# Hybrid encoder step on eight cores: attention accumulators are copied to SBUF by ScalarE and VectorE before the normalization reads them

## The chip, the cores and the metric

The kernel runs on all 8 cores of one Trainium2 chip, every core with the same program on its own share of the data. The metric is the device time of the slowest core in microseconds (us). The engines are named as in the profile: PE is TensorE's matmul, PEld its weight load, DVE is VectorE, ACT is ScalarE, POOL is GpSimd, SP is SyncE. Each engine works through its own instructions in the order in which the program emits them; semaphores order the engines among each other.

## The reference

One layer of a streaming encoder. A combined projection gives a pooling group, q, k and v. Mixer A is a trailing mean with a small linear map. Mixer B is differential attention, cut here to what the change touches:

```
logits = (q . k2) * ATT_SCALE + bias         # 2 maps per head, 64 dims each
a      = softmax(logits, axis=-1)
wts    = a[:, :, 0] - lam * a[:, :, 1]
o      = wts @ v
o      = rmsnorm(o, g_subln, 1e-5) * (1 - lambda_init)
```

The outputs of both mixers go through an output projection, a residual, a SwiGLU block (inner width 5632) and a final norm. There are 8 heads; a prompt of 4 streams with 2048 frames and 16 decode streams with 64 new frames each against a cache of 2064 rows.

## The kernel before

Each core owns 1024 prompt rows of one stream and two decode streams (128 rows). The stages follow one another: bias tables; norm and transpose of the input; projection and pooling mixer; attention, head by head; output projection; norm; SwiGLU in 11 groups; final norm and store.

**One head** of the attention stage (loop at line 782) starts with the projections for q, k and v (`proj_T`, `proj_tok`, matmul lines 650 and 680), which take the PSUM banks 0 to 7 in turn and wait on `qkv_free`, set to the last PE and DVE instruction of the head before (line 1025). Then come two query blocks of 512 columns, B = 0 and B = 1 (line 957). A block has 13 or 17 key tiles, times two maps. For each, `stageA` emits the score matmul (line 985) into one of three rotating banks and the exponential on ACT (with a bias add on DVE for the near tiles), and `stageB`, two steps behind, emits two matmuls: PT times V (line 1001) into accumulator bank 0 or 1, and PT times ones (line 1003), the softmax denominator, into bank 2 or 3. Every second step `pull` emits one piece of the decode streams' attention (`sample_gen`), whose accumulator is bank 4.

**After the last step of a block** `post_process` (line 749) is emitted. On DVE it takes the reciprocal of D0 (bank 2), multiplies O0 (bank 0) by it, the same for D1 and O1 (banks 3 and 1), and combines the two with lambda. On ACT it then emits a square of the result, which waits for the combination. The four accumulator banks count as free after the second multiply. The rest, `part2` (a matmul that sums the squares, line 770, then Ln and Exp on ACT, and a last multiply on DVE), is deferred: for B = 0 to step 10 of the next block, for B = 1 to right behind the block, ahead of the next head's projections.

So the emission order on ACT is: last exponentials of block 0, the square of `post_process`, first exponentials of block 1. On PE: last accumulating matmuls of block 0, three score matmuls of block 1, then the first accumulating matmul of block 1, which waits for its exponential (`te`) and for the banks (`acc[m_].free`, line 1000). `part2`'s matmul waits for the square (line 769).

Each operation on DVE and ACT first waits for the operation before it on its own engine (the wrapper in line 224). All of them carry line 226 in the profile, so groups are told apart by their tiles: `post_t` and `post_r` are the SBUF tiles of `post_process`, `pt` the exponentials of the prompt, `pts` those of the decode streams. Both users of `post_t` and `post_r`, `post_process` and `sample_gen`, take the two buffers in turn.

Of the kernel before, what the change touches and what calls it, by code (L numbers as in the profile page):

```python
# [6 lines left out]
F32 = mybir.dt.float32  # L7
BF16 = mybir.dt.bfloat16
AF = mybir.ActivationFunctionType
ALU = mybir.AluOpType  # L10
# [152 lines left out]
def build_program(dbg=None, stop_after=None, nheads=8):  # L163
# [41 lines left out]
    def newsem(name):  # L205
        nsem[0] += 1
        return nc.alloc_semaphore(name)

    PE = Eng(nc.tensor, newsem("s_pe"), False)
    ACT = Eng(nc.scalar, newsem("s_act"), True)  # L210
    DVE = Eng(nc.vector, newsem("s_dve"), True)
# [17 lines left out]
    nv, ns, ng = _Px(DVE), _Px(ACT), _Px(POOL)  # L229
# [27 lines left out]
    mem = Mem()  # L257
# [8 lines left out]
    cols = mem.alloc("cols", [128, 160], F32)  # L266
    C_NEGLAM, C_GCOL, C_EPS, C_SEPS, C_PSC, C_CFAR, C_FB, C_SSQ = 0, 1, 2, 3, 4, 12, 20, 28
# [20 lines left out]
    with nc.allow_non_contiguous_dma(reason="tiny param loads"):  # L288
        ds_misc.inc(nc.sync.dma_start(out=cols[:, C_PSC:C_PSC + 8],
                                      in_=pool_scale.ap().rearrange("(c p) -> p c", p=128)))  # L290
        ds_misc.inc(nc.sync.dma_start(out=cols[:, C_GCOL:C_GCOL + 1],
                                      in_=gsub.ap().rearrange("(p o) -> p o", o=1)))
    ds_misc.inc(nc.sync.dma_start(out=lamv[:].rearrange("p a b -> p (a b)"),
                                  in_=lam_in.ap().rearrange("a b -> (a b)").partition_broadcast(128)))
# [36 lines left out]
    for h in range(8):  # L331
        rb = rsb[h % 2]
        evs = []
        for c0 in range(0, LTOT, 512):
            n = min(512, LTOT - c0)
            bk = pring0.next()
# [4 lines left out]
            te = DVE(nv.tensor_copy(out=rb[:, c0:c0 + n], in_=bk.f32[:, 0:n]))  # L341
# [16 lines left out]
    bk = pring0.next()  # L358
# [8 lines left out]
    te = DVE(nv.tensor_copy(out=stateT[:].rearrange("p s c r -> p (s c r)"), in_=bk.f32[:, 0:256]))  # L367
# [132 lines left out]
    for j in range(8):  # L500
# [5 lines left out]
        for (c0, n, kind) in ((0, 512, 0), (512, 512, 1), (C_HALO, 144, 2)):  # L506
            bk = ringU.next()
# [6 lines left out]
            if kind < 2:  # L514
                te = ACT(ns.copy(out=u[:, 16 + c0:16 + c0 + 512], in_=bk.f32[:, 0:512]))
                evs.append(te)
            else:
                evs.append(ACT(ns.copy(out=u[:, 0:16], in_=bk.f32[:, 0:16])))
                uv = u[:, 1040:1200].rearrange("p (s c) -> p s c", c=80)
                te = ACT(ns.copy(out=uv[:, :, 16:80],  # L520
                                        in_=bk.f32[:, 16:144].rearrange("p (s c) -> p s c", c=64)))
# [4 lines left out]
        bk = ringU.next()  # L526
        PE.wait(evs, bk.free)
        for i3, a in enumerate((1024, 1104, 1184)):
# [3 lines left out]
        te = DVE(nv.tensor_copy(out=pst[j % 2][:, :], in_=bk.f32[0:16, 0:384]))  # L532
# [3 lines left out]
            out=p_o_v[:, :, j * 128:(j + 1) * 128], in_=pst[j % 2][:, :].rearrange("r (g n) -> r g n", n=128)))  # L536
        a_cur = u
        DVE.wait(evs)
        for st in range(g + 1):
# [4 lines left out]
                                                op=ALU.add))  # L544
# [4 lines left out]
                                                 in1=u[:, 16:UW], op0=ALU.mult, op1=ALU.subtract))  # L549
# [4 lines left out]
        if cc == 1:  # L554
            for dc in range(2):
                ch = 2 * g + dc
                for (src0, n, dst0) in ((16, 512, 0), (528, 512, 512), (1056, 64, 1024), (1136, 64, 1088)):
                    bk = ringU.next()
                    PE.wait(pb_ready, t_wp, bk.free)
                    for c2 in range(2):  # L560
# [4 lines left out]
                    te = ACT(ns.activation(out=abT[:, ch, dst0:dst0 + n], in_=bk.f32[:, 0:n], func=AF.Copy,  # L565
                                                  scale=cols[:, C_PSC + ch:C_PSC + ch + 1]))
# [48 lines left out]
    post_t = [mem.alloc(f"post_t{i}", [128, 512], F32) for i in range(2)]  # L615
    post_r = [mem.alloc(f"post_r{i}", [128, 512], F32) for i in range(2)]
    post_free = [[], []]
    post_i = [0]
    t1 = DVE(nv.memset(Qbd[0][:], 0.0))
    t2 = DVE(nv.memset(Qbd[1][:], 0.0))  # L620
# [111 lines left out]
    def softmax_unit(bk, nk, p0, kind, barg, pt_ap, s_tok):  # L732
        src = bk
        if kind == "far":
            ACT.wait(s_tok)
            return ACT(ns.activation(out=pt_ap, in_=src, func=AF.Exp, bias=barg, scale=ATT_SCALE)), None
        ti = tmpn_i[0] % 2
        tmpn_i[0] += 1
        n = src.shape[-1]
        tm = tmpn[ti][p0:p0 + nk, 0:n]  # L740
        DVE.wait(s_tok, tmpn_free[ti])
        td = DVE(nv.scalar_tensor_tensor(out=tm, in0=src, scalar=ATT_SCALE, in1=barg,
                                                op0=ALU.mult, op1=ALU.add))
        ACT.wait(td)
        te = ACT(ns.activation(out=pt_ap, in_=tm, func=AF.Exp))
        tmpn_free[ti] = [te]
        return te, td

    def post_process(O0, O1, D0, D1, n, h, dst_ap, pv_tok, acc_banks):
        pi = post_i[0] % 2  # L750
        post_i[0] += 1
        t0 = post_t[pi][:, 0:n]
        r = post_r[pi][:, 0:n]
        DVE.wait(pv_tok, post_free[pi])
        DVE(nv.reciprocal(out=r, in_=D0))
        tb = DVE(nv.tensor_tensor(out=t0, in0=O0, in1=r, op=ALU.mult))
        DVE(nv.reciprocal(out=r, in_=D1))
        tb2 = DVE(nv.tensor_tensor(out=r, in0=O1, in1=r, op=ALU.mult))
        for b_ in acc_banks:
            b_.free = [tb, tb2]  # L760
        tc_ = DVE(nv.scalar_tensor_tensor(out=t0, in0=r, scalar=cols[:, C_NEGLAM:C_NEGLAM + 1], in1=t0,
                                          op0=ALU.mult, op1=ALU.add))
        sqb = post_r[pi][:, 0:n].bitcast(BF16)[:, 0:n]
        ACT.wait(tc_)
        tsq = ACT(ns.activation(out=sqb, in_=t0, func=AF.Square))

        def part2():
            bk = ringS.next()
            PE.wait(tsq, bk.free)
            tk = PE.mark(nc.tensor.matmul(bk.f32[:, 0:n], lhsT=ones_b[:, :], rhs=sqb, start=True, stop=True))  # L770
            ACT.wait(tk)
            tl = ACT(ns.activation(out=r, in_=bk.f32[:, 0:n], func=AF.Ln, bias=cols[:, C_SEPS:C_SEPS + 1]))
            bk.free = [tl]
            te = ACT(ns.activation(out=r, in_=r, func=AF.Exp, scale=-0.5))
            DVE.wait(te)
            tf = DVE(nv.scalar_tensor_tensor(out=dst_ap, in0=t0, scalar=cols[:, C_GCOL:C_GCOL + 1], in1=r,
                                             op0=ALU.mult, op1=ALU.mult))
            post_free[pi] = [tf]
            abT_b_done.append(tf)
        return part2  # L780

    for h in range(nheads):
# [5 lines left out]
        for m_ in range(2):  # L788
            ds_b.inc(nc.sync.dma_start(out=bs15[:, m_, :], in_=bass.AP(rscr, rb + 655, [[LTOT - 1, 128], [1, 64]])))
            ds_b.inc(nc.sync.dma_start(out=bs16[:, m_, :], in_=bass.AP(rscr, rb + 527, [[LTOT - 1, 16], [1, 64]])))  # L790
            for s_ in range(2):
                ds_b.inc(nc.sync.dma_start(out=bsn[64 * s_:64 * s_ + 64, m_, :],
                                           in_=bass.AP(rscr, rb + 511, [[LTOT - 1, 64], [1, 64]])))
# [9 lines left out]
        for s in range(2):  # L803
            cs = cslots[s]
            POOL.wait(cs["free"])
            for (src, dst) in ((ck_v, cs["ktm"]), (cv_v, cs["vc"])):
                cs["ds"].inc(ng.dma_start(out=dst[:, 0:16, :],
                                                 in_=src[s, 0:2048, h, :].rearrange("(t p) d -> p t d", p=128)))
# [16 lines left out]
        def sample_gen():  # L825
            nonlocal pts_free
            for s in range(2):
# [7 lines left out]
                for g3 in range(3):  # L835
                    bk = ringS.next()
                    PE.wait(cs["ready"], bk.free)
                    if g3 < 2:
# [3 lines left out]
                        n = 1024  # L842
                    else:
                        tk = nc.tensor.transpose(bk.bf[:, 0:16], cs["ktm"][0:16, 16, :], ident_b[0:16, 0:16])
                        n = 16
                    tk = PE.mark(tk)
                    DVE.wait(tk)
                    te = DVE(nv.tensor_copy(out=cs["kcT"][:, g3 * 1024:g3 * 1024 + n], in_=bk.bf[:, 0:n]))
# [4 lines left out]
                for (c0, ncnt) in ((0, 4), (4, 4), (8, 4), (12, 3)):  # L853
                    bk = ringS.next()
                    PE.wait(t_kcT, t_qbd, bk.free)
                    for i in range(ncnt):
# [6 lines left out]
                    te = ACT(ns.activation(out=PTs[:, c0:c0 + ncnt, :].rearrange("p a b -> p (a b)"),  # L863
                                           in_=bk.f32[:, 0:ncnt * 128], func=AF.Exp,
                                           bias=cols[:, C_CFAR + h:C_CFAR + h + 1], scale=ATT_SCALE))
# [3 lines left out]
                bk = ringS.next()  # L869
# [10 lines left out]
                for (pa, nk_, col0, bt, slot) in ((0, 128, 0, bs15, 15), (0, 16, 128, bs16, 16), (p0, 64, 256, bsn, 17)):  # L880
                    te, td = softmax_unit(bk.f32[pa:pa + nk_, col0:col0 + 128], nk_, pa, "near",
                                          bt[pa:pa + nk_, :, :].rearrange("p a b -> p (a b)"),
                                          PTs[pa:pa + nk_, slot, :], tk)
# [6 lines left out]
                for which in range(2):  # L890
# [16 lines left out]
                    if which == 0:  # L907
# [3 lines left out]
                cs["free"] = [tk_pv]  # L911
                qbd_free[s] = [tk_pv]
                yield
                pi = post_i[0] % 2
                post_i[0] += 1
                t0 = post_t[pi][:, 0:128]
                r = post_r[pi][:, 0:128]
                DVE.wait(tk_pv, post_free[pi])
                DVE(nv.reciprocal(out=r, in_=SAcc.f32[:, 128:256]))
                tb = DVE(nv.tensor_tensor(out=t0, in0=SAcc.f32[:, 0:128], in1=r, op=ALU.mult))  # L920
                SAcc.free = [tb]
                tc_ = DVE(nv.scalar_tensor_tensor(out=t0[:, 0:64], in0=t0[:, 64:128],
                                                  scalar=cols[:, C_NEGLAM:C_NEGLAM + 1], in1=t0[:, 0:64],
                                                  op0=ALU.mult, op1=ALU.add))
                sqb = post_r[pi][:, 0:64].bitcast(BF16)[:, 0:64]
                ACT.wait(tc_)
                tsq = ACT(ns.activation(out=sqb, in_=t0[:, 0:64], func=AF.Square))
                yield
                bk = ringS.next()
# [3 lines left out]
                tl = ACT(ns.activation(out=r[:, 0:64], in_=bk.f32[:, 0:64], func=AF.Ln,  # L933
                                       bias=cols[:, C_SEPS:C_SEPS + 1]))
                bk.free = [tl]
                te = ACT(ns.activation(out=r[:, 0:64], in_=r[:, 0:64], func=AF.Exp, scale=-0.5))
                yield
                DVE.wait(te)
                tf = DVE(nv.scalar_tensor_tensor(out=abT[:, 8 + h, 1024 + 64 * s:1088 + 64 * s], in0=t0[:, 0:64],
                                                 scalar=cols[:, C_GCOL:C_GCOL + 1], in1=r[:, 0:64],  # L940
                                                 op0=ALU.mult, op1=ALU.mult))
                post_free[pi] = [tf]
                abT_b_done.append(tf)
                yield

        filler = sample_gen()

        def pull(n=1):
# [106 lines left out]
    for cb in range(4):  # L1055
        sl = wo[cb % 2]
        for tt in range(9):
            bk = ringF.next()
# [7 lines left out]
            te = DVE(nv.tensor_tensor(out=hv, in0=bk.f32[:, :], in1=hv, op=ALU.add))  # L1066
# [210 lines left out]
```

How the kernel before makes its waits and increments, by code:

```python
    def wait(self, *toks):  # L98
        for sem, v in _flat(toks):
            if self.seen.get(sem, 0) >= v:
                continue
            self.raw.wait_ge(sem, v)
            self.seen[sem] = v
# [1 line left out]
    def mark(self, inst):  # L105
        self.cnt += 1
        inst.then_inc(self.sem, 1)
        return (self.sem, self.cnt)
# [13 lines left out]
    def inc(self, inst):  # L122
        self.n += 1
        inst.then_inc(self.sem, 16)
        return (self.sem, 16 * self.n)
```

## Time and profile before

| what | value |
|---|---|
| two runs | 2964.99 and 3202.11 us, median 3083.55 us |
| profiled execution | 2965.02 us |
| its span, slowest core (core 3) | 2963.5 us |
| spans of the eight cores | 2939.5 to 2963.5 us |
| mean granted TensorE clock | 0.902 to 0.903 on every core |
| busy: PE, DVE, ACT, POOL | 2301.9, 938.9, 694.1, 187.3 us |

The profiled execution agrees with the lower of the two runs; the median lies half way between two executions that are 8% apart. The span is the time from the first to the last instruction of the core, 1.5 us less than the execution's time. Busy time of an engine is a sum over all stages; what a wait costs is read from the stage in which it lies.

### The profile page before, as it was taken

To read this page: it belongs to the slowest core of one execution; us is meant where nothing else is said; L and a number is where in the kernel's file an instruction comes from. 1 tells how busy PE (TensorE), PEld (TensorE's weight loads), DVE (VectorE), ACT (ScalarE), POOL (GpSimd) and SP (SyncE) were. 2 spreads that over 40 slices of the span, in tenths; PEclk is the share of its full clock that TensorE was granted. 3 is DMA by queue.
4 is the path that set the end of the run, shared out by engine and by line. 5 is a ranking of instruction groups with operands and counts; after the bars stand their busy time and mean duration, and the time that the engine had idled before them with its cause. 6 is when DMAs were issued, how large, how long until landed. Compare 5 with 4: busy or idle time off the path is not lost.

```text
span 2963.5 us, 39901 instructions; the slowest of 8 cores (2939.5 to 2963.5 us)
## 1 busy us (share of the span) xinstructions
PE 2301.9 (78%) x14616; PEld 1182.1 (40%) x14616; DVE 938.9 (32%) x1291; ACT 694.1 (23%) x1166; POOL 187.3 (6%) x251
## 2 busy tenths in 40 slices
PE   7323787777777777777784593699999999999994
PEld 3222352534344343435251242354455444544441
DVE  3342323232323232323323013113432343223436
ACT  0241215252434334343434003100000000000002
POOL 0001010101010101010000000100000000000000
PEclk9999897888787888889887796799999999999997
DMA  2436370505141422414131630953543534534403
GB/s 104 146 142 68 32 96 9 83 9 77 15 66 25 56 36 40 52 31 54 28 42 41 162 53 0 126 73 58 81 63 58 84 59 63 80 57 69 75 1 142
DMA packets 279526, 189.37 MB, mean 64 GB/s; under 512 B 142921, under 2 KB 261449, under 8 KB 273383
## 3 DMA queue, kind: packets, MB, share of 16 engines
q0 software_dynamic: 239040, 111.81, 30.3%
q1 hardware_dynamic: 40296, 75.00, 7.6%
q8 instruction: 122, 2.00, 0.3%
q14 instruction: 68, 0.56, 0.1%
HBM read 268.84 MB, written 29.75 MB: 101 GB/s over the span
## 4 chain that ended last, share of the span: by engine, by line
PE 67%; ACT 12%; DVE 12%; DMA 4%; issue 4%; ACTq 0%; DVEq 0%; POOL 0%; SPq 0%; POOLq 0%
PE bank L1131 12%; PE bank L1162 12%; PE bank L1134 11%; PE bank L650 7%; PE bank L680 6%; ACT pt L226 5%; DVE post_r L226 5%; PE bank L1061 4%; PE bank L338 2%; PE bank L510 2%; DVE tmpn L226 2%; PE bank L1001 2%; PE bank L985 2%; ACT pts L226 2%; DMA wo<-w_out 2%
## 5 line engine op out<-in xcount | busy, mean ns | idle before, releaser
L1131 PE MATMUL bank<-n2T,wgu 128*128 128x512 bf16 (+1 forms) x2112 | 367.0, 327 | 23.0 <-DMA wgu<-w_up 21.2
L226 DVE TENSOR_TENSOR hres<-bank,hres 128x512 f32<-128x512 f32 x432 | 298.6, 691 | 218.5 <-PE bank L1061 151.1
L1134 PE MATMUL bank<-n2T,wgu 128*128 128x512 bf16 (+1 forms) x2112 | 364.7, 326 | 0.0
L1162 PE MATMUL bank<-wd,actT 128*128 128x512 bf16 x1584 | 343.5, 379 | 0.0
L1001 PE MATMUL bank<-pt,Vb 128*128 128x512 bf16 (+1 forms) x480 | 199.2, 415 | 119.2 <-ACT pt L226 118.6
L226 DVE TENSOR_TENSOR actT<-bank,sgt 128x512 bf16<-128x512 f32 x132 | 73.7, 558 | 644.4 <-ACT sgt L226 644.4
L226 ACT ACTIVATE sgt<-bank 128x512 f32<-128x512 f32 x132 | 64.7, 490 | 900.7 <-PE bank L1134 898.9
L1131 PEld LDWEIGHTS bank<-n2T,wgu 128*128 128x128 bf16 x2112 | 178.9, 98 | 198.1 <-issue 31.0
L1134 PEld LDWEIGHTS bank<-n2T,wgu 128*128 128x128 bf16 x2112 | 179.0, 98 | 166.1
L985 PE MATMUL bank<-QT,KT 128*128 128x512 bf16 (+1 forms) x480 | 200.8, 427 | 51.0 <-ACT pt L226 34.5
L226 ACT ACTIVATE pt<-bank,cols 128x512 bf16<-128x512 f32 (+1 forms) x304 | 208.8, 687 | 98.7 <-PE bank L985 78.8
L1162 PEld LDWEIGHTS bank<-wd,actT 128*128 128x128 bf16 x1584 | 154.5, 98 | 184.6
L650 PE MATMUL bank<-xnT,w 128*128 128x512 bf16 (+2 forms) x1024 | 201.6, 362 | 21.2 <-DVE abT L226 18.5
L1003 PE MATMUL bank<-pt,ones_b 128*128 128x512 bf16 (+1 forms) x480 | 199.9, 417 | 0.0
L680 PE MATMUL bank<-w,xnT 128*128 128x128 bf16 x3072 | 174.1, 219 | 0.0
L680 PEld LDWEIGHTS bank<-w,xnT 128*128 128x128 bf16 x3072 | 172.3, 98 | 0.0
L1061 PE MATMUL bank<-wo,abT 128*128 128x512 bf16 x576 | 126.5, 383 | 51.1 <-DMA wo<-w_out 51.1
L650 PEld LDWEIGHTS bank<-xnT,w 128*128 128x128 bf16 x1024 | 95.3, 102 | 129.6 <-issue 49.6
L226 DVE RECIPROCAL post_r<-bank 128x512 f32<-128x512 f32 (+1 forms) x48 | 122.8, 2558 | 68.4 <-PE bank L905 39.7
L1001 PEld LDWEIGHTS bank<-pt,Vb 128*128 128x128 bf16 (+1 forms) x480 | 48.1, 100 | 201.4 <-issue 196.5
L226 ACT ACTIVATE pt<-tmpn 128x512 bf16<-128x512 f32 (+1 forms) x176 | 110.9, 630 | 74.3 <-DVE tmpn L226 46.6
L408 PE MATMUL bank<-ident_b,xb 128*128 128x128 bf16 (+1 forms) x288 | 32.3, 303 | 118.5 <-DVE xb L226 118.5
(123 smaller groups left out, 1672.4 us busy)
## 6 DMA issues: line engine op xcount, KB each, us to landing
wgu<-w_gate POOLq DMA_DIRECT2D x22, 1024.0 KB, 9.4
wgu<-w_up POOLq DMA_DIRECT2D x22, 1024.0 KB, 13.5
wd<-w_down POOLq DMA_DIRECT2D x11, 2048.0 KB, 12.9
xs<-xin SPq DMA_DIRECT2D x17, 1024.0 KB, 5.3
w<-w_in POOLq DMA_DIRECT2D x32, 512.0 KB, 7.6
rscr<-rsb SPq DMA_DIRECT2D x8, 1288.0 KB, 4.7
bown<-rscr SPq DMA_DIRECT2D x8, 1280.0 KB, 6.1
y<-yst SPq DMA_DIRECT2D x9, 1024.0 KB, 4.0
```

The lines of the kernel that those rows point to most:

```text
L226: return f(*a, **k)
L338: tk = PE.mark(nc.tensor.matmul(bk.f32[:, 0:n], lhsT=tabrep[:, h, :], rhs=oh[:, c0:c0 + n], start=True, stop=True))
L510: tk = nc.tensor.matmul(bk.f32[:, 0:n], lhsT=sl.t[:, c, :], rhs=xnT[:, c, c0:c0 + n], start=(c == 0), stop=(c == 15))
L650: tk = nc.tensor.matmul(bk.f32[:, 0:n], lhsT=sl.t[:, c, :], rhs=xnT[:, c, c0:c0 + n], start=(c == 0), stop=(c == 15))
L680: tk = nc.tensor.matmul(bk.f32[:, tt * 128:(tt + 1) * 128], lhsT=xnT[:, c, c0 + tt * 128:c0 + (tt + 1) * 128], rhs=sl.t[:, c, :], start=(c ...
L985: tk = PE.mark(nc.tensor.matmul(bk.f32[0:nk, :], lhsT=KT[:, kc0:kc0 + nk], rhs=QT[:, m_, q0:q0 + 512], start=True, stop=True))
L1001: nc.tensor.matmul(acc[m_].f32[:, :], lhsT=Vb[0:nk, vslot, :], rhs=PT[pi][0:nk, :], start=first, stop=last_)
L1003: tk = PE.mark(nc.tensor.matmul(acc[2 + m_].f32[:, :], lhsT=ones_b[0:nk, :], rhs=PT[pi][0:nk, :], start=first, stop=last_))
L1061: tk = nc.tensor.matmul(bk.f32[:, :], lhsT=abT[:, c, tt * 128:(tt + 1) * 128], rhs=sl.t[:, c, :], start=(c == 0), stop=(c == 15))
L1131: nc.tensor.matmul(bA.f32[:, 0:n], lhsT=sl.t[:, c, 0, sub * 128:(sub + 1) * 128], rhs=n2T[:, c, c0:c0 + n], start=(c == 0), stop=(c == 15))
L1134: tk = nc.tensor.matmul(bB.f32[:, 0:n], lhsT=sl.t[:, c, 1, sub * 128:(sub + 1) * 128], rhs=n2T[:, c, c0:c0 + n], start=(c == 0), stop=(c = ...
L1162: tk = nc.tensor.matmul(bk.f32[:, :], lhsT=actT[g % 2][:, i, tt * 128:(tt + 1) * 128], rhs=sl.t[:, i, cb * 512:(cb + 1) * 512], start=(i = ...
```

## The change

In `post_process` the four accumulators are first copied to SBUF: the two denominators by ACT, the two outputs by DVE. The banks count as free after the four copies. The reciprocals, multiplies and the combination then work in place on SBUF tiles. `post_process` always uses both pairs of `post_t` and `post_r` (one pair for each map), and the decode part gets three small tiles of its own.

```diff
+    spost_t = mem.alloc("spost_t", [128, 128], F32)
+    spost_r = mem.alloc("spost_r", [128, 128], F32)
+    spost_q = mem.alloc("spost_q", [128, 64], BF16)
...
     def post_process(O0, O1, D0, D1, n, h, dst_ap, pv_tok, acc_banks):
-        pi = post_i[0] % 2
-        post_i[0] += 1
-        t0 = post_t[pi][:, 0:n]
-        r = post_r[pi][:, 0:n]
-        DVE.wait(pv_tok, post_free[pi])
-        DVE(nv.reciprocal(out=r, in_=D0))
-        tb = DVE(nv.tensor_tensor(out=t0, in0=O0, in1=r, op=ALU.mult))
-        DVE(nv.reciprocal(out=r, in_=D1))
-        tb2 = DVE(nv.tensor_tensor(out=r, in0=O1, in1=r, op=ALU.mult))
+        O0s, D0s, O1s, D1s = post_t[0][:, 0:n], post_r[0][:, 0:n], post_t[1][:, 0:n], post_r[1][:, 0:n]
+        ACT.wait(pv_tok, post_free[0])
+        c1 = ACT(ns.copy(out=D0s, in_=D0))
+        c2 = ACT(ns.copy(out=D1s, in_=D1))
+        DVE.wait(pv_tok, post_free[0])
+        c3 = DVE(nv.tensor_copy(out=O0s, in_=O0))
+        c4 = DVE(nv.tensor_copy(out=O1s, in_=O1))
         for b_ in acc_banks:
-            b_.free = [tb, tb2]
+            b_.free = [c1, c2, c3, c4]
+        DVE.wait(c1, c2)
+        DVE(nv.reciprocal(out=D0s, in_=D0s))
+        DVE(nv.tensor_tensor(out=O0s, in0=O0s, in1=D0s, op=ALU.mult))
+        DVE(nv.reciprocal(out=D1s, in_=D1s))
+        DVE(nv.tensor_tensor(out=O1s, in0=O1s, in1=D1s, op=ALU.mult))
+        tc_ = DVE(nv.scalar_tensor_tensor(out=O0s, in0=O1s, scalar=cols[:, C_NEGLAM:C_NEGLAM + 1], in1=O0s,
                                           op0=ALU.mult, op1=ALU.add))
...
         ACT.wait(tc_)
-        tsq = ACT(ns.activation(out=sqb, in_=t0, func=AF.Square))
+        tsq = ACT(ns.activation(out=sqb, in_=O0s, func=AF.Square))
...
# in sample_gen
-                pi = post_i[0] % 2
-                post_i[0] += 1
-                t0 = post_t[pi][:, 0:128]
-                r = post_r[pi][:, 0:128]
+                pi = 1
+                t0 = spost_t[:, 0:128]
+                r = spost_r[:, 0:128]
...
-                sqb = post_r[pi][:, 0:64].bitcast(BF16)[:, 0:64]
+                sqb = spost_q[:, 0:64]
```

`part2` is emitted at the same places, with the new names of the tiles.

## Rows read from the trace of the kernel before

**Rows 1.** The page's chain that ended last: shares of the span by line.
```profile
PE bank L1131 12%; PE bank L1162 12%; PE bank L1134 11%; PE bank L650 7%; PE bank L680 6%; ACT pt L226 5%; DVE post_r L226 5%; PE bank L1061 4%; PE bank L338 2%; PE bank L510 2%; DVE tmpn L226 2%; PE bank L1001 2%; PE bank L985 2%; ACT pts L226 2%; DMA wo<-w_out 2%
```
**Rows 2.** Waits, attention stage (460 to 1620 us): engine, line, releaser: total, times, longest us.
```profile
ACT post_r L226 <- DVE post_t L226: 180.5, 32, 10.8
...
PE bank L1001 <- ACT pt L226: 116.5, 87, 9.9
...
PE bank L770 <- ACT post_r L226: 83.9, 8, 10.5
```
**Rows 3.** Timeline, head 0, block 0 to 1: start us, duration us, instruction, idle before.
```profile
481.67 1.56 PE L985 MATMUL bank<-QT,KT 128*16 128x512 bf16 x3
481.91 3.36 DVE L226 RECIPROCAL post_r<-bank 128x512 f32<-128x512 f32 x1 [1.58 <-PE bank L1003]
...
485.37 0.69 DVE L226 TENSOR_TENSOR post_t<-bank,post_r 128x512 f32<-128x512 f32 x1
486.17 3.36 DVE L226 RECIPROCAL post_r<-bank 128x512 f32<-128x512 f32 x1
489.63 0.69 DVE L226 TENSOR_TENSOR post_r<-bank,post_r 128x512 f32<-128x512 f32 x1
490.44 0.75 DVE L226 SCALAR_TENSOR_TENSOR post_t<-post_r,cols,post_t 128x512 f32<-128x512 f32 x1
...
491.34 0.63 ACT L226 ACTIVATE post_r<-post_t 128x512 bf16<-128x512 f32 x1 [10.75 <-DVE post_t L226]
492.06 2.23 ACT L226 ACTIVATE pt<-bank,cols 16x512 bf16<-16x512 f32 x3
...
493.09 0.58 PE L1001 MATMUL bank<-pt,Vb 16*128 16x512 bf16 x1 [9.86 <-ACT pt L226]
```
**Rows 4.** Chain of waits, 478 to 550 us, end of block 1: start us, duration us.
```profile
541.88 0.64 ACT post_r L226
542.52 0.24 issue
542.76 0.60 PE bank L770
...
545.98 4.43 PE bank L650 x10
```
**Rows 5.** DVE's groups by shape: count, busy us, mean ns, idle before.
```profile
L226 DVE RECIPROCAL post_r<-bank 128x512 f32<-128x512 f32 x32 | 107.4, 3357 | 27.9 <-PE bank L1003 26.2
...
L226 DVE COPY rsb<-bank 128x512 f32<-128x512 f32 x40 | 27.6, 691 | 39.2 <-PE bank L338 39.2
...
L226 DVE RECIPROCAL post_r<-bank 128x128 f32<-128x128 f32 x16 | 15.3, 958 | 40.5 <-PE bank L905 39.7
...
L226 DVE TENSOR_TENSOR ut<-u 128x1199 f32<-128x1199 f32 x8 | 11.3, 1408 | 1.0 <-DVE pst L226 0.3
...
L226 DVE RECIPROCAL cols<-cols 128x1 f32<-128x1 f32 x35 | 5.7, 164 | 72.3 <-ACT cols L226 71.5
...
L226 DVE CAST ident_b<-ident_f 128x128 bf16<-128x128 f32 x1 | 0.2, 227 | 2.1 <-POOL ones_f L226 2.1
```
**Rows 6.** ACT's groups by shape: count, busy us, mean ns, idle before.
```profile
L226 ACT COPY kst<-bank 128x512 f32<-128x512 f32 x32 | 18.8, 586 | 100.8 <-PE bank L680 91.3 <-DMA kout<-kst 9.4
...
L226 ACT ACT_TABLE_LOAD x6 | 7.7, 1283 | 43.5 <-PE bank L1134 30.4 <-DVE lamt L226 10.3 <-DVE tmpn L226 2.6
```
**Rows 7.** Windows: stretch, length, busy by engine, granted clock (1.00 full), DMA share, GB/s.
```profile
486.00:490.00 4.00, 0.00 (x0) 0.00 (x0) 3.79 (x3) 0.00 (x0) 0.00 (x0) 0.50 0.00 0
...
499.00:500.00 1.00, 1.00 (x5) 0.40 (x4) 0.56 (x1) 0.69 (x1) 0.00 (x0) 0.80 0.00 0
...
550.00:551.00 1.00, 1.00 (x4) 0.34 (x3) 0.00 (x0) 0.00 (x0) 0.00 (x0) 0.70 0.96 342
...
653.00:654.00 1.00, 1.00 (x6) 0.33 (x5) 0.17 (x1) 0.69 (x1) 0.00 (x0) 1.00 0.00 0
```
**Rows 8.** PE's timeline, head 1, block 0 to 1: start us, duration us, idle before.
```profile
645.67 0.58 PE L1001 MATMUL bank<-pt,Vb 16*128 16x512 bf16 x1 [9.87 <-ACT pt L226]
```

More of the change, by code:

```diff
@@ L749, in post_process @@
     def post_process(O0, O1, D0, D1, n, h, dst_ap, pv_tok, acc_banks):
-        pi = post_i[0] % 2
-        post_i[0] += 1
-        t0 = post_t[pi][:, 0:n]
-        r = post_r[pi][:, 0:n]
-        DVE.wait(pv_tok, post_free[pi])
-        DVE(nv.reciprocal(out=r, in_=D0))
-        tb = DVE(nv.tensor_tensor(out=t0, in0=O0, in1=r, op=ALU.mult))
-        DVE(nv.reciprocal(out=r, in_=D1))
-        tb2 = DVE(nv.tensor_tensor(out=r, in0=O1, in1=r, op=ALU.mult))
-        for b_ in acc_banks:
-            b_.free = [tb, tb2]
-        tc_ = DVE(nv.scalar_tensor_tensor(out=t0, in0=r, scalar=cols[:, C_NEGLAM:C_NEGLAM + 1], in1=t0,
+        O0s, D0s, O1s, D1s = post_t[0][:, 0:n], post_r[0][:, 0:n], post_t[1][:, 0:n], post_r[1][:, 0:n]
[5 more added lines that the diff above has]
+        c4 = DVE(nv.tensor_copy(out=O1s, in_=O1))
+        for b_ in acc_banks:
+            b_.free = [c1, c2, c3, c4]
[5 more added lines that the diff above has]
+        tc_ = DVE(nv.scalar_tensor_tensor(out=O0s, in0=O1s, scalar=cols[:, C_NEGLAM:C_NEGLAM + 1], in1=O0s,
                                           op0=ALU.mult, op1=ALU.add))
-        sqb = post_r[pi][:, 0:n].bitcast(BF16)[:, 0:n]
+        sqb = post_r[0][:, 0:n].bitcast(BF16)[:, 0:n]
         ACT.wait(tc_)
-        tsq = ACT(ns.activation(out=sqb, in_=t0, func=AF.Square))
+        tsq = ACT(ns.activation(out=sqb, in_=O0s, func=AF.Square))
         def part2():
@@ L771, in part2 @@
             ACT.wait(tk)
-            tl = ACT(ns.activation(out=r, in_=bk.f32[:, 0:n], func=AF.Ln, bias=cols[:, C_SEPS:C_SEPS + 1]))
+            tl = ACT(ns.activation(out=D1s, in_=bk.f32[:, 0:n], func=AF.Ln, bias=cols[:, C_SEPS:C_SEPS + 1]))
             bk.free = [tl]
-            te = ACT(ns.activation(out=r, in_=r, func=AF.Exp, scale=-0.5))
+            te = ACT(ns.activation(out=D1s, in_=D1s, func=AF.Exp, scale=-0.5))
             DVE.wait(te)
-            tf = DVE(nv.scalar_tensor_tensor(out=dst_ap, in0=t0, scalar=cols[:, C_GCOL:C_GCOL + 1], in1=r,
+            tf = DVE(nv.scalar_tensor_tensor(out=dst_ap, in0=O0s, scalar=cols[:, C_GCOL:C_GCOL + 1], in1=D1s,
                                              op0=ALU.mult, op1=ALU.mult))
-            post_free[pi] = [tf]
+            post_free[0] = [tf]
             abT_b_done.append(tf)
```

## The prediction

> **What bounds the kernel now.** I read the views in four steps. The page's chain first: most of it is matmul lines of the stages behind attention, and the one place that this change can reach is DVE's post_r with 5% of the span [rows 1]. Then the waits of the attention stage: ACT's square waits 180.5 us for DVE's post_t, most of it in the 16 long ones, one behind each block, of up to 10.8 us, and PE waits up to 9.9 us in line 1001 for an exponential and up to 10.5 us in line 770 for the square [rows 2]. There are 8 heads with two blocks each, so 16 block ends, and at each PE stands still. Third, the timeline of one end. The last accumulating matmul ends, DVE starts the first reciprocal at 481.91 and its fifth operation at 490.44, ACT's square starts at 491.34, the first exponential of the next block at 492.06, and PE accumulates again at 493.09 [rows 3]. Three score matmuls of the next block ran at 481.67, inside the stall; they need no accumulator. Last, the chain of waits at the other kind of end, behind block 1: square at 541.88, line 770 at 542.76, the next head's first projection at 545.98 [rows 4].
>
> The reader is to see what ends each stall. In front of block 1 the banks came free at the end of the second multiply, 489.63 + 0.69 = 490.32; PE resumed at 493.09, released by the exponential. The bank was 2.8 us early. The exponential is late because in ACT's order it stands behind the square, and the square waits for all five DVE operations. Behind block 1 PE's next instruction is line 770, which waits for the square itself. So at all 16 ends the length of DVE's chain up to the square sets the end, and the release of the banks at none.
>
> **The change, part by part.**
>
> *The early release.* The banks come free after the copies in place of after the second multiply, 8.41 us behind DVE's start. No PE instruction that waits for a bank is released by it: the square stays emitted ahead of the next block's exponentials. Gain: 0. What is late next is what was late before.
>
> *DVE's two copies.* They come ahead of the five operations. A copy of 128x512 f32 from PSUM takes 691 ns [rows 5]; an operation of that length takes 0.80 us from start to start (485.37 to 486.17, 0.69 of it busy [rows 3]). Two are 1.60 us, in DVE's order, with nothing beside them that PE could do. On the path, at every end.
>
> *ACT's two copies.* 586 ns each from PSUM [rows 6], with the gap of 0.1 us about 1.27 us. ACT is idle there (10.75 us before the square [rows 3]) and starts at the same semaphore as DVE, so they end 0.3 us before DVE's pair, and DVE's added wait for them costs 0. Without that cover, as when ACT were still at an exponential, the excess would stand on the path; but the last matmul waited for the last exponential, so none is pending.
>
> *The multiplies and the combination on SBUF.* A two-source f32 operation wholly on SBUF takes 1408 ns for 1199 columns; with the PSUM operation's 691 ns for 512 that is 717 / 687 = 1.04 ns a column [rows 5], one line through both. So a multiply on SBUF costs 0.69 again: 0. The combination already read SBUF alone.
>
> *The reciprocals on SBUF.* This is the one price that no row gives. From PSUM, 512 columns take 3357 ns and 128 take 958 [rows 5]: 2399 / 384 = 6.25 ns a column and 158 ns fixed, six times the 1.04 of a plain operation, so the arithmetic sets the pace, not the read. The only reciprocal on SBUF has one column: 164 ns, where the line gives 158 + 6 = 164. One column can't show a rate. The lower end: a one-source f32 cast on SBUF takes 227 ns for 128 columns, (227 - 158) / 128 = 0.54 ns a column, about half of the 1.04. If the reciprocal did likewise, it would take 158 + 1600 = 1758 ns, 1.60 us less. The upper end is the measured 3357: no row shows an SBUF source slower by more than 0.06 us. I take 3357, since the 6.25 ns are six times what a read needs.
>
> This cast row agrees with a rule of the Trainium skill, VectorE: DVE Perf Modes, "Why PSUM operands drop a tier": a one-source f32 operation may run at two elements per cycle from SBUF and at one from PSUM. The same page's "Rules for kernel authors" advises a copy to SBUF first when many operations follow on a matmul's output. By that rule the reciprocals would halve and the sum would change sign (third case below). Against it stands the skill's Vector Engine (DVE) Microarchitecture Reference, "3.2 Anatomy of a single slice": the reciprocal spans all eight slices and takes the whole pipeline; no row here shows a long reciprocal on SBUF.
>
> *The tiles.* The decode part no longer shares post_t and post_r; no wait for their release stands among the long ones, so 0. POOL, SP and the DMA issues keep their order; those of the next head move later with the stall.
>
> *The clock.* The granted clock is at 0.50, 1.2 GHz, from 486 to 490, while PE stands [rows 7], and is still there when it resumes. It is back at full in the window 499 to 500 (mean 0.80, so at 499.4), 6.3 us after 493.09; at 550.6 (mean 0.70 of its window), 4.6 us after 545.98; at 653.0, 7.3 us after 645.67 [rows 3, 4, 7, 8]. A stall that is 1.6 us longer falls to the same level, so I take 0. The spread is the bound: 2.7 us at half speed are 1.35 us of work, either way, 22 us over 16 ends.
>
> **The sum.** 16 x 1.60 = 25.6 us on every core's path. The profiled execution took 2965.0 us (span 2963.5), so 2990.6, 0.9% more. That execution is at the level of the lower run; the median of 3083.55 is half way up to a second run of 3202.11, and I forecast executions like the profiled one.
>
> **The rivals.**
>
> *Forecast, slower by 0.9%:* 2991, with the clock's bound 2969 to 3013. Chance 0.82.
>
> *The bank's release decides after all.* Then the next block starts with the copies: 8.41 - 1.49 = 6.9 us earlier at the 8 inner ends, 1.6 later at the 8 outer ones: 2965 - 55 + 13 = 2923; with the outer ends too, 2965 - 110 = 2855. For it speaks only that PE's wait names both. Against it: the bank was 2.8 us early [rows 3], and line 770 waits for no accumulator. It would decide only if exponentials of the next block stood ahead of the square. Chance 0.04, half of it for each size.
>
> *The reciprocal runs at two columns a step from SBUF:* 2 x 1.60 us less at each end against 1.60 more: 2965 - 25.6 = 2939. For it: the cast row. Against it: 6.25 ns a column. Chance 0.08.
>
> *The copies on ACT bring table loads, and it is slower by 2%.* A load takes 1283 ns [rows 6]. One ahead of the copies brings the denominators at 1.28 + 1.27 = 2.55 us, 0.95 after DVE's pair; one more ahead of the square adds 1.28. With the 1.60 that is 3.83 us, 16 times 61: 3026. The point from which it decides is 59 / 16 = 3.7 us an end. Against it: 6 loads in the whole program, with 32 such copies among exponentials in this stage. Chance 0.04.
>
> The remaining 0.02 is for what I don't see.
>
> **How the numbers follow.** 2991 is the likeliest case. The range 2969 to 3013 is that case with the clock's bound; it leaves out 0.16 for the rivals and little else. About 2% is what a measurement of this kernel can tell from no change: 2906 and 3024. Under 2906 is half of the release case and a share of the unseen: 0.03. Above 3024 are the table loads and the forecast with a clock that comes back later than in any row: 0.06. Within: 0.91.
>
> **What would show it.** In the new profile DVE's chain starts with two copies of 0.69, the square starts some 11.0 us after DVE's start in place of 9.43, PE's waits in lines 1001 and 770 grow to about 11.5 and 12.1 us, and the reciprocals still read 3357 ns. The attention stage is 25 us longer and the others the same. The prediction is wrong if the reciprocal's mean falls toward 1758, if PE resumes before the first exponential behind the square, if table loads stand at the copies, or if a stage outside attention moves.

## The result

| | before | after |
|---|---|---|
| median of all runs, us | 2965.43 (10 runs) | 2993.22 (11 runs) |
| lowest, us | 2963.09 | 2989.30 |
| ratio to before, 95% interval | | 1.0085 [1.0072, 1.0099] |
| span of the profiled execution, slowest core, us | 2963.5 | 2987.2 |

The change makes the kernel 0.85% slower, some 25 us (21 to 29 by the interval). Some executions of every kernel ran with the cores of one die at a lower clock, and the ratios and the times below leave them out: without them the medians are 2964.7 us (8 executions) and 2991.1 us (7), 26.3 apart, and the medians of all runs in the table are 27.8 apart. For e2 and e7 there is no ratio, and their times stand instead.

**Where the time went.** The timeline of the changed kernel in front of block 1 of head 0, the same place as [rows 3] (start us, duration us, instruction, idle before):

```profile
480.86 1.56 PE L990 MATMUL bank<-QT,KT 128*16 128x512 bf16 x3
481.07 1.26 ACT L226 COPY post_r<-bank 128x512 f32<-128x512 f32 x2 [1.30 <-PE bank L1008]
481.10 1.49 DVE L226 COPY post_t<-bank 128x512 f32<-128x512 f32 x2 [1.59 <-PE bank L1008]
482.69 3.35 DVE L226 RECIPROCAL post_r<-post_r 128x512 f32<-128x512 f32 x1
486.15 0.69 DVE L226 TENSOR_TENSOR post_t<-post_t,post_r 128x512 f32<-128x512 f32 x1
486.94 3.35 DVE L226 RECIPROCAL post_r<-post_r 128x512 f32<-128x512 f32 x1
490.40 0.69 DVE L226 TENSOR_TENSOR post_t<-post_t,post_r 128x512 f32<-128x512 f32 x1
491.21 0.75 DVE L226 SCALAR_TENSOR_TENSOR post_t<-post_t,cols,post_t 128x512 f32<-128x512 f32 x1
492.07 0.46 DVE L226 COPY qbd<-QT 64x64 bf16<-64x64 bf16 x2
492.39 0.63 ACT L226 ACTIVATE post_r<-post_t 128x512 bf16<-128x512 f32 x1 [10.06 <-DVE qbd L226]
493.11 2.23 ACT L226 ACTIVATE pt<-bank,cols 16x512 bf16<-16x512 f32 x3
494.15 0.58 PE L1006 MATMUL bank<-pt,Vb 16*128 16x512 bf16 x1 [11.73 <-ACT pt L226]
```

The pair of copies on DVE takes 1.59 us from its start to the first reciprocal (481.10 to 482.69). The five operations behind it are as long as in [rows 3]. The banks are free at 482.59, and nobody uses them for 11.6 us: PE resumes at 494.15, still released by the exponential behind the square. Its stall is 11.73 us in place of 9.86. This end is longer than most: the square starts 1.18 us behind the start of the combination here, and 0.90 or 0.91 at the other ends, before and after; why is not shown. At six of the eight ends in front of block 1 the stall is 11.44 or 11.45, as in head 1:

```profile
650.71 0.58 PE L1006 MATMUL bank<-pt,Vb 16*128 16x512 bf16 x1 [11.45 <-ACT pt L226]
```

The waits of PE in the attention stage (line, releaser: total, times, longest, us), beside [rows 2]:

```profile
PE bank L1006 <- ACT pt L226: 131.3, 90, 12.0
...
PE bank L776 <- ACT post_r L226: 96.5, 8, 12.1
```

Both grow, by 14.8 and 12.6 us in sum. The sixteen long waits alone, one at each block end, grow by 26.0: by 1.57 to 1.59 at fourteen ends, by 1.87 and 2.10 at two. The rest lies in short waits for exponentials. The groups by shape (count, busy us, mean ns, idle before) answer to [rows 5] and [rows 6]:

```profile
L226 DVE RECIPROCAL post_r<-post_r 128x512 f32<-128x512 f32 x32 | 107.3, 3352 | 3.3
...
L226 DVE TENSOR_TENSOR post_t<-post_t,post_r 128x512 f32<-128x512 f32 x32 | 22.1, 692 | 3.3
L226 DVE COPY post_t<-bank 128x512 f32<-128x512 f32 x32 | 22.1, 692 | 27.8 <-PE bank L1008 26.2
```
```profile
L226 ACT COPY post_r<-bank 128x512 f32<-128x512 f32 x32 | 18.8, 586 | 18.9 <-PE bank L1008 17.5
...
L226 ACT ACT_TABLE_LOAD x6 | 7.7, 1283 | 43.2 <-PE bank L1139 30.0 <-DVE lamt L226 10.5 <-DVE tmpn L226 2.4
```

The reciprocal costs 3352 ns on SBUF and 3357 from PSUM, the multiply 692 on both. So the copies make nothing behind them cheaper, and ACT's pair brings no table load (6 as before).

### The profile page after: what moved, and what is told of

Its sections match the earlier page's. It is cut to its first block, busy times and chain, and to the rows that moved or that the text cites. A ratio compares the mean times of both kernels' runs of the same rounds, so it can differ in the third digit from the quotient of the medians.

```text
span 2987.2 us, 40077 instructions; the slowest of 8 cores (2965.5 to 2987.2 us)
## 1 busy us (share of the span) xinstructions
PE 2299.6 (77%) x14616; PEld 1182.1 (40%) x14616; DVE 961.0 (32%) x1323; ACT 712.8 (24%) x1198; POOL 187.3 (6%) x251
## 4 chain that ended last, share of the span: by engine, by line
PE 67%; DVE 12%; ACT 12%; DMA 4%; issue 4%; ACTq 0%; DVEq 0%; POOL 0%; SPq 0%; POOLq 0%
PE bank L1136 12%; PE bank L1167 11%; PE bank L1139 11%; PE bank L653 7%; PE bank L683 6%; ACT pt L226 5%; PE bank L1066 4%; DVE post_r L226 4%; PE bank L338 2%; PE bank L510 2%; PE bank L1006 2%; PE bank L990 2%; DVE post_t L226 2%; DVE tmpn L226 2%; PE bank L1008 2%
## 5 line engine op out<-in xcount | busy, mean ns | idle before, releaser
L1006 PE MATMUL bank<-pt,Vb 128*128 128x512 bf16 (+1 forms) x480 | 201.4, 420 | 134.2 <-ACT pt L226 133.8
L226 DVE SCALAR_TENSOR_TENSOR tmpn<-bank,bown 128x512 f32<-128x512 f32 x144 | 99.6, 692 | 44.4 <-PE bank L990 14.5
## 6 DMA issues: line engine op xcount, KB each, us to landing
wgu<-w_up POOLq DMA_DIRECT2D x22, 1024.0 KB, 13.7
```

Of the source, the lines that this page charges most:

```text
L226: return f(*a, **k)
L1006: nc.tensor.matmul(acc[m_].f32[:, :], lhsT=Vb[0:nk, vslot, :], rhs=PT[pi][0:nk, :], start=first, stop=last_)
```

## The experiments

Theory 1 is the prediction's: DVE's chain up to the square sets all 16 block ends, since the square stands ahead of the next block's exponentials on ACT and ahead of `part2`'s matmul on PE; the early release is worth nothing in this order. The rivals: the release gave something and the copies cost more; or the loss came from elsewhere (ACT's copies, tiles, clock).

**e1: the banks are released late.** The copies stay; only the release moves back.

```diff
-        b_.free = [c1, c2, c3, c4]        # ahead of the reciprocals
+        b_.free = [c1, c2, tb2]           # behind the second multiply
```

> The changed kernel, but banks count as free only behind the second multiply, as late in the chain as in the kernel before. Theory 1 (the length of DVE's chain up to the square sets every block end, the early release is worth nothing): as the changed kernel, 2993 us, within 5. Rival (the early release gave something, and the copies cost more than 1.6 us an end): it is 6.9 us later at up to 8 ends, up to 3048 us.

Ratio 1.0107 [1.0082, 1.0131], which overlaps the change's interval. The two executions, 2997.67 (profiled) and 3002.50 us, lie 4.7 and 9.5 us above the expected 2993; on that chip the kernel before took 2968.7 us (median), 4 more than in the result. PE's waits are those of the change, whose first line reads 133.8 in the same window (440 to 1650 us); the second has the same sum:

```profile
PE bank L1006 <- ACT pt L226: 132.5, 90, 11.9
PE bank L776 <- ACT post_r L226: 96.5, 8, 12.1
```

The release, 8.5 us earlier (482.59) or later (behind the second multiply, 491.09 in the change's timeline), shows in none of PE's waits. The rival's 3048 would be a ratio near 1.03, and is out.

**e2: DVE's copies are made twice.**

```diff
+        DVE(nv.tensor_copy(out=O0s, in_=O0))
+        DVE(nv.tensor_copy(out=O1s, in_=O1))
         c3 = DVE(nv.tensor_copy(out=O0s, in_=O0))
         c4 = DVE(nv.tensor_copy(out=O1s, in_=O1))
```

> The changed kernel with DVE's two copies made twice. Theory 1: 1.60 us more at each of 16 ends, 2993 + 25.6 = 3019 us; the square starts 12.6 us after DVE's first copy. Rival (the 28 us came from the clock, the tiles or ACT's copies, not from DVE's copies on the path): under 3000 us.

3022.5 and 3023.6 us, where the kernel before took 2968.7 on the same chip: 1.018 of it, and so 28 to 30 us over the change with its 1.0085 (25.6 expected). In the timeline four copies take 3.18 us to the first reciprocal, 1.59 more than two:

```profile
472.53 3.07 DVE L226 COPY post_t<-bank 128x512 f32<-128x512 f32 x4 [1.58 <-PE bank L1010]
475.71 3.35 DVE L226 RECIPROCAL post_r<-post_r 128x512 f32<-128x512 f32 x1
```

16 times 1.59 is 25.4. For the 3 to 4 us beyond it no cause is shown; the mean granted clock of the cores is 0.894 to 0.897 here and 0.901 to 0.904 in the change.

**e5: no copies on ACT.** The reciprocals read the denominators from PSUM.

```diff
-        c1 = ACT(ns.copy(out=D0s, in_=D0))
-        c2 = ACT(ns.copy(out=D1s, in_=D1))
...
-        DVE(nv.reciprocal(out=D0s, in_=D0s))
+        DVE(nv.reciprocal(out=D0s, in_=D0))
...
+        r1 = DVE(nv.reciprocal(out=D1s, in_=D1))
+        b_.free = [c3, c4, r1]            # for all four banks
```

> The changed kernel without ACT's two copies: both reciprocals read the denominators from PSUM, DVE's two copies stay. Theory 1 (ACT's copies lie beside DVE's and cost nothing; only DVE's two stand in the chain): as the changed kernel, ratio 1.0085 to the kernel before, within 0.003. Rival (ACT's copies or DVE's wait for them carry part of the 28 us): a ratio under 1.005.

Ratio 1.014 [1.0068, 1.0213]: wide, since it rests on two executions 25 us apart (2992.45 and 3017.49), but it holds 1.0085 and shuts out 1.005. The profiled execution took 2992.45 us. PE's stall in front of block 1 is 11.56 us at seven of eight ends, 0.12 more than the 11.44 that most ends of the change show:

```profile
491.76 0.58 PE L1002 MATMUL bank<-pt,Vb 16*128 16x512 bf16 x1 [11.56 <-ACT pt L226]
```

So ACT's copies lie beside DVE's and carry no part of the loss. (The edit also frees all banks later, which e1 shows to be worth nothing in this order.)

**e3 and e4: the square goes behind the next block's exponentials,** in the kernel before (e3) and in the changed one (e4). The square of block 0 becomes a closure, and the decode pieces of block 1, which need DVE, start when DVE's chain is over:

```diff
-                if i % 2 == 0:
+                if i % 2 == 0 and (B == 0 or i >= 10):
                     pull()
-                if i == 10 and deferred:
-                    deferred.pop()()
+                if i == 12 and deferred:
+                    deferred[0][0]()          # the square
+                if i == 14 and deferred:
+                    deferred.pop()[1]()       # part2
```

> The kernel before, with the square of block 0 emitted at step 12 of block 1 (its second part at step 14) and the decode pieces of block 1 from step 10 on, so that the exponentials of block 1 stand ahead of the square on ACT; no copies. Theory 1: PE now waits for the banks, free 8.4 us after DVE's start in place of 11.2 for the exponential: 2.7 us less at 8 ends, and up to 2.3 more since three exponentials are ready by then: 2926 to 2944 us. Rival (the release was what PE waited for, or the moved decode pieces cost as much): 2965 us or above.

> The changed kernel with the same reordering as e3. Theory 1: the early release pays now, PE resumes 1.8 us after DVE's start in place of 11.2, 9.4 us less at 8 ends, 1.6 more at the 8 others: 2965 - 75 + 13 = 2903 us, some 30 us under e3. Rival (copies and early release are worth nothing even then): e3 plus 13 to 26 us, about 2960.

e3: ratio 0.9943 [0.9925, 0.9961], 17 us less, where 21 to 39 were forecast: the shorter stall came (9.86 to 7.24 us at each of 8 ends, 21 us), the further gain from exponentials lying ready did not. e4: 0.9821 [0.9797, 0.9844], 53 us less where 62 were forecast, 36 under e3. Now PE's stall names another releaser. e3, without copies, waits for the bank:

```profile
483.64 0.75 DVE L226 SCALAR_TENSOR_TENSOR post_t<-post_r,cols,post_t 128x512 f32<-128x512 f32 x1
483.67 0.58 PE L1005 MATMUL bank<-pt,Vb 16*128 16x512 bf16 x1 [7.24 <-DVE post_r L226]
```

and e4, with them, resumes while DVE is still at its first reciprocal:

```profile
476.21 1.26 ACT L226 COPY post_r<-bank 128x512 f32<-128x512 f32 x2 [1.30 <-PE bank L1012]
476.24 1.49 DVE L226 COPY post_t<-bank 128x512 f32<-128x512 f32 x2 [1.58 <-PE bank L1012]
477.83 3.35 DVE L226 RECIPROCAL post_r<-post_r 128x512 f32<-128x512 f32 x1
477.84 2.23 ACT L226 ACTIVATE pt<-bank,cols 16x512 bf16<-16x512 f32 x3 [0.37 <-PE bank L994]
478.88 0.58 PE L1010 MATMUL bank<-pt,Vb 16*128 16x512 bf16 x1 [1.32 <-ACT pt L226]
```

I had put the resumption at 1.8 us behind DVE's start. It comes at 2.64: ACT's copies stand ahead of the exponential and end at 477.47; it starts at 477.84, 1.60 behind DVE's start, and PE needs 1.04 more. (At five of the eight ends the exponential follows the copies at once, and PE's wait is 1.04 us.) The short stall doesn't keep the clock up either: the windows of e4 (stretch, length, busy by engine, granted clock, DMA) show that it fell within 473 to 474, before PE's wait began at 477.56, and stayed at 0.50 until past 486.

```profile
473.00:474.00 1.00, 0.83 (x4) 0.14 (x2) 0.50 (x1) 0.81 (x3) 0.00 (x0) 0.60 0.00 0
...
482.00:483.00 1.00, 1.00 (x3) 0.29 (x2) 0.92 (x1) 0.69 (x1) 0.00 (x0) 0.50 0.00 0
...
486.00:487.00 1.00, 1.00 (x4) 0.39 (x3) 0.89 (x2) 0.61 (x1) 0.00 (x0) 0.57 0.00 0
487.00:488.00 1.00, 1.00 (x7) 0.42 (x5) 0.45 (x3) 0.74 (x2) 0.00 (x0) 1.00 0.00 0
```

The slow clock would also account for the exponentials lying ready in e3 bringing less than I had hoped: PE at half speed needs 1.28 us a step there (score matmuls at 482.58 and 483.86 in e4, at 487.37 and 488.65 in e3), more than ACT's 0.69 and a gap of 0.1. I did not separate the two in a run.

**e6 and e7: the other kind of end as well,** without the copies (e6) and with them (e7). The next head's q and k projections are emitted first, and wait for the work ahead of the post-processing:

```diff
+            while B == 1 and pull():                      # the decode pieces that are left
+                pass
+            qkv_free = [PE.last, DVE.last]                # ahead of post_process
+            bias_free = [PE.last, DVE.last, ACT.last]
             deferred.append(post_process(...))
...
-        pull(4)
-        deferred.pop()()
-        while pull():
-            pass
-        qkv_free = [PE.last, DVE.last]
-        bias_free = [PE.last, DVE.last, ACT.last]
+        tail = deferred.pop()                             # the last head runs it here
...
# next head, behind the q and k projections
+        if tail: tail[0]()                                # the square
         lastk2, _ = proj_tok(sl, h, k_o, False)
+        if tail: tail[1]()                                # part2
```

> e3 (square of block 0 later, no copies), and at the other kind of end too: the next head's q and k projections are emitted ahead of the square and the second part of block 1, and they wait for the last work of block 1 ahead of the post-processing, not behind it. Theory 1: PE's first projection then waits for bank 0, free 8.4 us behind DVE's start; before, the projection started 13.5 us behind it. 5 us less at 7 ends: e3's 2950 - 35 = 2915 us. Rival (the outer ends are set by something else, as the loads of the biases or weights): e3's time.

> The same reordering as e6, on the changed kernel. Theory 1: the banks are free 1.6 us behind DVE's start, the projection starts at 1.8 in place of 15.1: 13.3 us less at 7 ends, e4's 2913 - 93 = 2820 us, within 20; some 95 us under e6, all of it from the early release less the price of the copies. Rival (the release is worth as little here as in the change): within 20 us of e6.

e6: ratio 0.9816 [0.9797, 0.9834], 2907 us, 8 under the forecast. e7: 2808 us, one execution, 12 under the forecast and 99 under e6 on the same chip. In e6 the two waits for banks remain (line, releaser: total, times, longest, us):

```profile
PE bank L650 <- DVE post_r L226: 61.9, 7, 8.8
PE bank L1010 <- DVE post_r L226: 58.1, 8, 7.4
```

In e7 the projection waits for the copies alone, 1.9 us:

```profile
521.46 1.49 DVE L226 COPY post_t<-bank 128x512 f32<-128x512 f32 x2 [1.45 <-PE bank L1017]
523.04 3.35 DVE L226 RECIPROCAL post_r<-post_r 128x512 f32<-128x512 f32 x1
```
```profile
523.19 22.11 PE L653 MATMUL bank<-xnT,w 128*128 128x512 bf16 x104 [1.91 <-DVE post_t L226]
```

**e8: e7 without ACT's copies,** as in e5.

> e7 without ACT's two copies: banks 0 and 1 are free 1.6 us behind DVE's start, banks 2 and 3 only behind the second reciprocal, 9.3 us behind it. Theory 1 (once the order lets the release through, each bank's release is worth its time): the first accumulating matmul into bank 2 waits 7.5 us longer at 8 inner ends, 60 us; the outer ends need bank 2 some 7 us into the projections, 0 to 2 us at 7 ends: 2808 + 60 = 2868 us, 2850 to 2885. Rival (ACT's copies are as good as worthless here too, as in e5): 2808, within 10.

Ratio 0.9867 [0.9848, 0.9887], 2925 us: 114 above e7's kernel on the same chip (e9), where I expected 42 to 77. My expectation described another kernel than the edit makes: e5's line gives all four banks the same release, behind the second reciprocal, so banks 0 and 1 are late too and all 15 ends wait:

```profile
PE bank L653 <- DVE post_r L226: 67.4, 7, 9.6
PE bank L1011 <- DVE post_r L226: 64.3, 8, 8.0
```

Against e7 the wait is 7.7 us longer at 7 ends (9.6 and 1.9) and 6.8 on average at 8 (8.0, and 1.0 to 1.8 for the exponential): 109 of the 114. The run shows what a late release costs in this order; what ACT's pair alone is worth, with banks 0 and 1 free early, was not tried.

**e9: e7 again,** for an interval.

> e7's kernel again, for an interval beside the kernel before on the same chip: 2808 us, a ratio of 0.947, within 0.003.

2810.57 us median of 5 runs, ratio 0.9482 [0.9464, 0.9501]: 5.2% faster than the kernel before, and so faster than both kernels of the case.

## Why the prediction was right, and where it was not

**The mechanism held.** PE was released by the exponential and by the square, not by the banks; the copies lengthened the chain ahead of both. e1 and e5 show that neither the release nor ACT's copies count in this order, e2 that DVE's copies do, nearly one for one, and e3 to e9 that the release counts as soon as the square is out of the way. The new tiles of the decode part were not tried apart; the growth of the sixteen waits, 26.0 us, leaves nothing over for them. The rival of the release had its condition right and its price too low: 2855 us with both kinds of end, where e9 took 2811.

**The sum held.** 25.6 us were forecast; the ratio makes it 21 to 29, and the medians are 26.3 apart (2990.6 forecast, 2991.1 measured). By head, on core 1 of both, from the last multiply of `part2` behind block 1 of head 0 to that of head 7: before (1614.92 - 543.41) / 7 = 153.07 us, after (1643.68 - 548.87) / 7 = 156.40; 3.33 a head is 1.67 an end against 1.60, and the eight cores show 1.55 to 1.67. In the latest core the attention stage ends at 1643.68 in place of 1616.86, 26.8 us. The spans of the two profiled executions differ by 23.7, so what lies behind attention is 3 us shorter there; one profile of each kernel can't tell that from no change.

**The step that failed is the last: what a measurement tells from no change.** I took 2%, for which I gave no row, put the forecast's 0.9% under "within", and laid 0.91 on it. The interval is 0.14% to either side. So 0.85% is a loss that is measured, and treating 0.9% as no change was wrong: eight executions before and seven after were enough to tell it. The terms of the sum held, one of them by luck (the clock, below). The number itself also stands on the lower of the two executions then known, because the profiled one was at that level; against their median of 3083.55 it would read as a gain, and ten executions put that median at 2965.43. Two executions 8% apart could not show which level would be the median.

**The terms put at 0.** The multiplies cost 692 ns, as the line through the rows said. The reciprocal costs 3352 ns on SBUF and 3357 from PSUM: its 6.25 ns a column don't depend on where the source lies, and the rival of two columns a step (2939 us) fell. The table loads did not come. The fallen rival had a rule behind it: the Trainium skill, VectorE: DVE Perf Modes, "Why PSUM operands drop a tier", says that an f32 operation on a PSUM operand is held to the slowest rate, since the faster one needs both read ports of SBUF. The trace shows that the reciprocal gains nothing from an SBUF source. That agrees with what the Trainium skill's Vector Engine (DVE) Microarchitecture Reference, "3.2 Anatomy of a single slice", says of the reciprocal: its chain spans all eight slices and takes the whole pipeline.

**The clock.** This term was put at 0 too, and it came out near 0 by luck. In the change the clock came back at 502.0, 7.9 us after PE resumed at 494.15, and at 553.3, 3.5 us after 549.77:

```profile
502.00:503.00 1.00, 1.00 (x6) 0.45 (x6) 0.17 (x1) 0.47 (x2) 0.00 (x0) 0.97 0.00 0
```
```profile
553.00:554.00 1.00, 1.00 (x5) 0.44 (x4) 0.00 (x0) 0.00 (x0) 0.00 (x0) 0.87 0.97 332
```

Before, the same two took 6.3 and 4.6 [rows 7]. Other ends, read from windows of 1 us, are alike: in front of block 1 the clock came back 6.3 to 7.4 us behind the resumption before, and 6.1 to 9.0 in the change; behind block 1 4.6 to 5.1 before, and 2.7 to 4.3 in the change. So it did move, past the 4.6 to 7.3 that I took as its bounds. By the means (1.1 to 1.2 us later at 8 ends, as much earlier at 7) the two kinds of end about cancel, and the sum was not touched.

## What to carry to other kernels

Before a buffer is freed earlier, look at what releases the engine that would use it: where the wait names another engine's result, look at what stands ahead of that result in that engine's order. A cheap operation that waits for a long chain, emitted ahead of the next stage's work, holds that stage as firmly as a full buffer does. The same copies cost 0.85% in one order and are worth 3.3% in the other (ratio 0.9816 without them in e6, 0.9482 with them in e9; 99 us), so the order is changed first, and the buffer after it.

## What the runs showed that I had not expected

In front of block 1 the granted clock falls before the stall, at all eight ends before and at seven of eight in the change. At the end shown it is at 0.50 from 478.2, 4.2 us before PE's wait begins at 482.42; in e4 from 473.2, 4.4 us before the wait begins, with PE busy 0.72, 0.19 and 0.60 of the three windows of 1 us ahead. So the stall that e4 shortens from 11.7 to 1.3 us still leaves the clock at 0.50 for some 8.0 us behind the resumption (478.88 to about 486.9); the whole low stretch is 13.7 us there and 23.9 in the change. The cores of the two profiled executions fall into two groups some 20 us apart (before 2939.5 to 2943.6 and 2955.5 to 2963.5; after 2965.5 to 2970.4 and 2984.3 to 2987.2). In other executions other cores are in each, and some cores lie between; what decides it was not tried.
